# Output weights requested at the landing of the last input weight block; residual adds and gated transposes placed one slot elsewhere in the seam

### Which function is being tuned?

```python
h = rmsnorm(x, w_norm1)
proj = h @ w_in                       # (1024, 4096): q,f,i,g of HGRN2, q,k,v,g of retention
f = lb + (1 - lb) * sigmoid(f);  k = 1 - f
# HGRN2:     S_t = diag(f_t) S_{t-1} + k_t i_t^T,  o_t = S_t^T q_t,  rmsnorm, * silu(g)
# retention: rotary q, k; S_t = gamma S_{t-1} + k_t v_t^T, o_t = S_t^T q_t, groupnorm, * silu(g)
x = x + concat(o_a, o_b) @ w_out      # (1024, 1024)
h = rmsnorm(x, w_norm2)
up = h @ w_ffn_in                     # (1024, 5632), then a causal conv of width 3 over positions
x = x + (silu(g) * u) @ w_ffn_out     # (2816, 1024)
y = rmsnorm(x, w_norm_f)
# x_prompt (8, 2048, 1024) from zero state, x_sample (128, 8, 1024) from given states
```

### What was edited?

POOL requests both halves of `Wout` after `rsx(3)`, once block GB has landed, and no longer after `Sdec(1)` and the landing of `Sin[1]`. In step 3 PE runs `Pq` ahead of `Py`. In the seam PE runs `Pu(15)` ahead of `Pog(14)`; ACT normalises the readout of tile 15 in slot 8 as a whole; DVE adds the residual of tiles 14, 16 and 15 one slot earlier.

```diff
@@ pool
             rp(0)
             rsx(3)
+            e.wait_ge(l_win[GB], 16)
+            load_wout(0)
+            load_wout(1)
             rp(2)
             mvp(0)
             Sdec(1)
-            e.wait_ge(l_sin[1], 16)
-            load_wout(0)
-            load_wout(1)
             esc(0)
@@ tensor, steps 3 to 16
                 Prk(i)
+                if i == 3:
+                    Pq(i)
                 Py(k1, 0)
                 Py(k1, 1)
                 Pu(k)
-                Pq(i)
+                if i > 3:
+                    Pq(i)
                 Po(k)
@@ tensor, tail
                 elif c == 2:
+                    Pu(15)
                     Pog(14)
-                    Pu(15)
@@ scalar, tail
                 elif c == 8:
-                    onx(15, range(4))
-                elif c == 9:
-                    onx(15, range(4, 8))
+                    onx(15)
@@ vector, tail
                     Sadd(15)
-                elif c == 4:
                     x1x(14)
                 elif c == 5:
                     ogx(16)
                 elif c == 6:
                     stats(15)
-                elif c == 8:
+                elif c == 7:
                     x1x(16)
                 elif c == 9:
                     ogx(15)
                 elif c == 10:
                     h2x(14)
-                elif c == 12:
+                elif c == 11:
                     x1x(15)
```

### What did one profiled run look like?

The page is one execution under the profiler, slowest core; times in us unless marked ns, Lnnn a source line. Parts: engine busy times, 40 slices in busy tenths (PEclk is TensorE's granted clock), DMA queues, the critical chain, the costliest instruction groups (busy, mean ns, idle before and its releaser), DMA issues.

```text
span 918.9 us, 20292 instructions; the slowest of 8 cores (915.4 to 918.9 us)
## 1 busy us (share of the span) xinstructions
PE 875.9 (95%) x5992; PEld 474.6 (52%) x5992; DVE 619.0 (67%) x1089; ACT 511.4 (56%) x1139; POOL 380.2 (41%) x728
## 2 busy tenths in 40 slices
PE   2997899999999999999899999999999999999997
PEld 2654566666666666644444554445544445444443
DVE  1765477777777777767677358884488865788722
ACT  3355477777777777577664245563355634465411
POOL 5025456555444444483443234443244433344400
PEclk9998899999999999999999999999999999999999
DMA  9998536433343344599999621001320012300013
GB/s 174 167 190 157 133 97 143 98 109 109 108 109 108 110 109 108 120 165 182 170 190 164 192 90 64 1 1 56 107 92 1 1 50 78 116 7 2 3 46 115
DMA packets 33209, 92.85 MB, mean 101 GB/s; under 512 B 3536, under 2 KB 9936, under 8 KB 33104
## 3 DMA queue, kind: packets, MB, share of 16 engines
q1 hardware_dynamic: 25776, 63.77, 23.4%
q0 software_dynamic: 7328, 27.79, 19.8%
HBM read 88.68 MB, written 30.65 MB: 130 GB/s over the span
## 4 chain that ended last, share of the span: by engine, by line
PE 79%; DMA 9%; DVE 4%; issue 3%; ACT 2%; POOL 2%; DVEq 0%; POOLq 0%; ACTq 0%; SPq 0%
PE ps L1268 25%; PE ps L1228 17%; PE ps L908 17%; PE ps L1086 6%; DMA RA_win<-w_in 4%; PE ps L900 3%; PE ps L889 3%; DMA RA_wfi<-w_fi 2%; DMA RA_wout<-w_out 2%; PE ps L1240 2%; DVE cc L1951 1%; ACT cc L1599 1%; DVE cc L1954 1%; PE ps L1023 1%; PE ps L1051 1%
## 5 line engine op out<-in xcount | busy, mean ns | idle before, releaser
L1268 PE MATMUL ps<-h2T,RA_wfi 128*128 128x512 bf16 x1280 | 281.6, 379 | 2.1 <-DVE cc L1954 1.2
L1268 PEld LDWEIGHTS ps<-h2T,RA_wfi 128*128 128x128 bf16 x1280 | 122.8, 98 | 156.7 <-issue 14.8
L908 PE MATMUL ps<-RA_win,hT 128*128 128x512 bf16 x816 | 189.0, 379 | 1.8 <-DMA RA_win<-w_in 1.8
L1951 DVE SCALAR_TENSOR_TENSOR cc<-ps,convw,cc 128x511 f32<-128x511 f32 x176 | 131.1, 745 | 51.6 <-ACT carry L1604 50.3
L1228 PE MATMUL ps<-Wfo,actT 128*128 128x512 bf16 x704 | 159.9, 379 | 0.0
L1954 DVE SCALAR_TENSOR_TENSOR cc<-ps,convw,cc 128x510 f32<-128x510 f32 x176 | 131.7, 748 | 19.0 <-DVE cc L1951 0.9
L1599 ACT ACTIVATE cc<-ps,convw 128x512 f32<-128x512 f32 x176 | 132.5, 772 | 20.9 <-PE ps L1268 15.8
L844 POOL TENSOR_TENSOR actT<-cc,sgl 128x512 bf16<-128x512 f32 x88 | 102.0, 1161 | 56.7 <-DVE cc L1954 47.0
L908 PEld LDWEIGHTS ps<-RA_win,hT 128*128 128x128 bf16 x816 | 76.0, 98 | 83.9 <-issue 6.0
L1552 ACT ACTIVATE sgl<-cc 128x512 bf16<-128x512 f32 x88 | 55.4, 630 | 113.0 <-POOL cc L825 93.9
L1228 PEld LDWEIGHTS ps<-Wfo,actT 128*128 128x128 bf16 x704 | 67.1, 98 | 72.7
(11 more groups left out here) (186 smaller groups left out, 1333.5 us busy)
## 6 DMA issues: line engine op xcount, KB each, us to landing
RA_wfi<-w_fi POOLq DMA_DIRECT2D x10, 1024.0 KB, 21.6
X<-x SPq DMA_DIRECT2D x18, 512.0 KB, 5.5
x1s<-X SPq DMA_DIRECT2D x17, 512.0 KB, 3.3
X<-x1s SPq DMA_DIRECT2D x17, 512.0 KB, 3.5
RA_win<-w_in POOLq DMA_DIRECT2D x8, 1024.0 KB, 27.2
Sin<-ss SPq DMA_DIRECT2D x16, 512.0 KB, 5.7
nss<-Sin SPq DMA_DIRECT2D x16, 512.0 KB, 5.2
y<-X SPq DMA_DIRECT2D x16, 512.0 KB, 2.6
```

Source lines behind the costliest of these rows:

```text
L908: ins = e.matmul(bank(bk), lhsT=hT[i % 3][:, k, :], rhs=Win[:, m, k, :], start=k == 0, stop=k == 7)
L1268: ins = e.matmul(bank(f % 4), lhsT=w, rhs=h2T[:, :, k, :], start=k == 0, stop=k == 7)
L1951: k = own.mark(e.scalar_tensor_tensor(out=cv[:, 1:512], in0=up[:, 0:511], scalar=w1, in1=cv[:, 1:512], op0=ALU.mult, op1=ALU.add))
```

### How long did it take before?

| what | before |
| --- | --- |
| time, median of 3 runs | 919.91 us (919.42 to 1075.34) |
| the profiled execution's own time | 920.43 us |
| its span (slowest core; all cores 915.4 to 918.9) | 918.9 us |
| PE busy | 875.9 us (95%) |
| DVE, ACT, POOL busy | 619.0, 511.4, 380.2 us |
| chain that ended last, by engine | PE 79%, DMA 9%, DVE 4%, issue 3% |
| of it, RA_win, RA_wfi, RA_wout transfers | 4%, 2%, 2% |
| PE busy in 104 to 392 us (steps 4 to 16) | 287.77 of 288 us |

### What was expected?

PE was taken to set the end nearly everywhere, except at the first use of Wout. From 919.9 us, 8 (entry) and 0.5 (seam) were taken off, giving 911.4; predicted 911.5 us, 8 in 10 between 907.5 and 916.5.

### What happened to the run time?

The edit hardly moved the run time (-0.32%).

| what | before | after |
| --- | --- | --- |
| time, median | 918.44 us | 915.77 us |
| ratio to before, 95% interval | | 0.9968 (0.9956 to 0.9979) |
| the same kernel again, on another occasion | 918.43 us | 917.42 us, ratio 0.9989 (0.9980 to 0.9998) |
| the profiled execution's own time | 920.43 us | 915.47 us |
| its span, slowest core | 918.9 us | 913.9 us |

The ratios and intervals are of the fast runs alone; in the slow ones the cores of a die work at a lower granted clock, and these runs are in the medians. The change makes the kernel 1.0 to 2.9 us faster by the ratios: the two measurements of it differ by more than their intervals. The forecast was a gain of 8.5 us, counted from 919.9 us, the median of the first three runs of the kernel before; over eight runs that median is 918.44 us.

A forecast was written before the change was run, and what follows sets the result against it.

The forecast's parts named there:

- 8 in the entry: Step 3's Wout waits: about 10 us gone, about 2 given back; steps 4 to 16 are PE's, so 8 reach the seam.
- later state loads: After the early Wout request: with the residual add behind Py, no longer hidden by Pq, they give back about 2 us.
- The second half should land near 90: Second half of Wout in step 3: needed at 95.3 us, to land near 90, with 5.2 us of DMA time unused.
- some 9.5 us: Wout's request at 75.41 us can go out that much earlier, as GB's last SP request goes out by 66.39.
- Of the 11.6 us about 10 go.: PE at Wout's first use: 8.0 us standing plus 3.6 us slow matmuls, of which about 10 us vanish.
- Pq fills 1.8 us of what stays of the wait.: Step 3: Pq, moved ahead of Py, fills 1.8 us of PE's remaining wait for Wout's second half.
- I expect the clock to stay up.: PE around Wout's first use: no clock drop expected; slow matmuls there had cost 3.6 us.
- Most of what is won in the seam returns; I count 0.5 us.: Seam: of 2.9 us gated-readout waits Pu(15) covers some 0.6; most of the gain returns as longer Wfi wait; net 0.5 us.
- the share of Wfi: Seam: PE already waits 0.9 us for Wfi behind busy DMA engines, and most time won ahead returns there.

### Why was the prediction wrong?

The forecast was 911.5 us (907.5 to 916.5), a gain of 8.5 us: 8 in the entry, 0.5 in the seam. Measured were 915.77 us and a gain of 2.9 us, in a second measurement 917.42 us and 1.0 us. The direction held. That 915.77 us lies in the range is luck: the forecast started from 919.9 us and the kernel before measured 918.44, and 917.42 us lies outside.

**The main cause** is in two steps. The early request brought PE forward by 7.1 us where the forecast had 10, since the landing of Wout's second half, which PE can't pass, moved by only 4.5 us. And of that 3.3 to 3.7 us were given back where the forecast had 2, at a wait for ACT, which itself stood for a state load. So 3.4 to 4.1 us reached the seam, and not 8.

**What was given back.** At the start of `Po(1)` PE is 7.1 us ahead (from 43.4 to 36.3 us after the first score product, mean of eight cores; the other three profiles with this entry have 36.0, 37.1 and 38.1). About half of that is lost behind it: PE comes to the transpose of tile 0 (`T2(0)`) before that tile is normalised, stands there for 1.8 us as a mean, and on the three cores that stand 2.4 to 2.6 us works at 1.2 GHz behind it (8 matmuls in 3.43 us on one, not 1.89). The tile isn't ready since ACT first stands for the landing of the next state block `Sin[3]` (10.60 us on the slowest core), whose cast is ahead of the normalisations in its order. With that cast moved behind them, and nothing else changed, the wait was gone on every core, the stretch from `Po(1)` to the end of the last step took 279.0 us and not 281.1 to 282.3 (278.6 before), the last step ended 2.1 to 2.8 us earlier than in the changed kernel, and the time was 0.9957 (0.9942 to 0.9972) of before. The forecast named later state loads as a cost. This one was not later: its cast started 38.6 us after the first score product before and 38.1 after. ACT had stood for it before too, and PE, which came later then, did not feel it.

**"The second half should land near 90", some 5 us earlier.** It was 4.5 us earlier as a mean of the cores (37.1 to 32.6 us after the first score product; 4.0 in the kernel with `Pq` left behind `Py`). This step held. The forecast had Wout asked for "some 9.5 us" earlier, where its own rows give 75.41 - 66.39 = 9.0; it was 8.7 us, from 17.2 to 8.5 us after the first score product on the profiled cores. The estimate took the idle share of the DMA engines for unused capacity. They filled it, the share went from 0.37 to 1.01 in the stretch that had been idle, but in the 17 us around it moved 3.05 MB and not 2.95: the state and x loads, which had run at 292 GB/s by themselves, shared with Wout at 175 to 185 GB/s in all, counted as they land.

**"Of the 11.6 us about 10 go."** This was the step that was mis-sized most: 7.1 went. The forecast added the standing for both halves (8.0 us) and the slow matmuls of both (3.6 us). But PE can't pass the landing of the second half, so what it loses ahead of that landing is no gain of its own. What counts is how far the landing moves, 4.5 us, and how much shorter the work behind it gets, 2.6 us (6.3 from there to `Po(1)` before, 3.7 after), together 7.1. Most of the 2.6 us is `Pq`, which no longer stands there: with `Pq` left behind `Py` it was 6.0 us, the gain at `Po(1)` 4.3 us, and what was given back by the last step 0.9 us.

The other part of that step held: the first half came before PE wanted it, and PE did not wait for it.

**"Pq fills 1.8 us of what stays of the wait."** It does: with `Pq` left in its old place the wait for Wout was 4.5 us, with it 2.7. No gain from it shows in the time, since PE then stood at `T2(0)`. Without the reordering the time was 915.39 us, ratio 0.9967 (0.9956 to 0.9977), against 0.9968 and 0.9989 with it.

**"I expect the clock to stay up."** It did not. PE's clock was at 1.2 GHz for 11.1 us before and 4.3 us after between 60 and 115 us (mean of cores). On the profiled core it fell after the stop of 2.51 us at the gated readout, and again at the stop of 2.42 us at `T2(0)`.

**A wait that the forecast did not see** is that stop at the gated readout (`Pog(0)`): a mean of 0.5 us before, 1.7 after. Two things go with it in the traces. On five cores of before PE had just stood 2.1 to 3.5 us for DVE's copy `qz` and so came late to the readout; that wait is gone after. And POOL now stands 1.59 us for the landing of the last input block before it issues the transfers, and comes 1.5 us later to scaling the state (20.3 us after the first score product and not 18.8; 76.40 to 80.14 us, 3.74 us), across DVE's gate multiply at 78.26, which took 2.44 us; its median over the 17 tiles is 0.70 us. The Trainium skill, GPSIMD Engine Reference, Specifications, says that GpSimd's SBUF interfaces are shared with VectorE, with contention for VectorE instructions that have two SBUF inputs. The multiply has two, and the trace agrees: 2.44 us beside POOL's work, 0.70 without. On five of the eight cores the multiply ended 0.54 to 0.56 us after POOL's scaling did, however long it had been at it (1.49 to 2.44 us). No run moved POOL's work away. It would probably win little, as PE would come earlier to the same landing of Wout.

**"Most of what is won in the seam returns; I count 0.5 us."** Right in kind, wrong in place. The waits of 0.9 and 1.0 us for the residual adds went, and the longest wait for the gated readout of tile 15 rose to 3.2 us with a spell at 1.2 GHz behind it. The path from its readout to its transpose goes over four engines and took 25.3 us before and 26.4 after, so what PE saves between the two comes back at the end of it. The seam's moves alone took 1.0009 (1.0000 to 1.0019) of the time before. I first held the normalisation in one piece to be at fault; cut in two again, the waits were 4.3 us and not 4.5, and the time no better, 0.9980 (0.9969 to 0.9990). From the last `Pf(16)` to the end of the span all eight profiles took 537.1 to 538.1 us, whichever way the seam was ordered. It was not the share of Wfi: its wait is not in the two profiles of the changed kernel at all, and where a kernel with the seam's moves shows it, it is a mean of 0.1 to 1.0 us.

**What stays open** is why the same changed kernel measured 0.9968 once and 0.9989 once. The work up to the first score product takes 56.2 to 58.1 us in the profiles, with the same code, and the start of the second half of `Py(0)` differs by up to 4.7 us between the cores of one execution; which of them made the difference wasn't isolated.

### What carries over to other kernels?

When a late transfer holds an engine, take as gain how far its last landing moves plus how much shorter the work behind it gets, and not the sum of all that was slow around it. Then follow the next two or three waits of that engine: whatever is fed by another engine that itself waits for a transfer is where the gain ends, and an order on that other engine that puts the wait behind the urgent work keeps it. Look there also for a stop on the other engine that is already in the profile before and costs nothing yet: ACT's for `Sin[3]` was 12.76 us long on the slowest core, and it began to cost when PE came 5 us earlier. An early request fills idle DMA time, but other transfers in it can land later: the load of `convw` took 7.2 us from request to landing before and 21.0 after, while `Sin[3]` was ready at nearly the same time.

### What did the runs show of the hardware?

- Idle share is not free bandwidth. The state and x loads alone moved 292 GB/s at a share of 0.91; with weights among them 175 to 185 GB/s at a share of 0.99 to 1.01. The weights are counted at the two bytes an element at which they land (1 MB for a half of Wout); they are read at four.
- A DVE multiply of 128x1024 bf16 with two SBUF inputs took 2.44 us beside two POOL multiplies of 128x1024 f32, and 0.70 us as its median.
- A DVE copy of 128x64 bf16 took 0.17 us on the three cores of before that started it 0.03 us after POOL began to issue Wout's transfers, and 3.72 to 5.16 us on the five that started it 0.2 to 1.7 us after. There it ended 0.04 to 0.05 us after POOL's scaling of the state did, and PE stood 2.1 to 3.5 us for it.
- One stop of PE of 2.4 us was followed by 8 matmuls in 3.43 us that take 1.89 us at full clock. In the seam a stop of 3.2 us was followed by 16 matmuls in 4.9 to 5.3 us that take 3.62. These two waits cost about half as much again as they lasted; the stop of 1.60 us for Wout was followed by 8 matmuls at full clock (1.89 us).
